# Feed-forward columns of seven products: another order of bank taking, one more copy by ScalarE

## What was changed

Bank `b` is taken before `e`. TensorE no longer waits for `b` to be free ahead of product 1; ScalarE does, ahead of its copy of product 1 into `b`. After product 7 ScalarE copies `b` into a new slot `u3`, and product 4 waits for this copy; before, it waited for VectorE's addition of `b` to `p5`. VectorE's addition now takes `u3` and `p5`, both in SBUF, and stands ahead of its work on product 3. A column takes five `Tm` slots of the ring, where it took four. The step on a row of the modulation weights (`mod_step`) goes from the turn of product 6 to that of product 7 on VectorE.

```diff
@@ TensorE, seven @@
-                b = {"a": take("o", name, "a", columns=half), "e": take("o", name, "e", columns=half),
-                     "b": take("o", name, "b", over=half)}
-                after = {6: ("spread", name), 7: ("copied", name), 2: ("spread", name), 3: ("kept", name), 4: ("two", name)}
+                b = {"a": take("o", name, "a", columns=half), "b": take("o", name, "b", over=half),
+                     "e": take("o", name, "e", columns=half)}
+                S.put(b["b"][1], "over", name)
+                after = {6: ("spread", name), 7: ("copied", name), 2: ("spread", name), 3: ("kept", name), 4: ("third", name)}
...
                     if x.m == 1:
                         freed(b["a"][1])
-                        freed(b["b"][1])
                     elif x.m == 5:
                         freed(b["e"][1])
@@ ScalarE, seven @@
                     if x.m == 1:
                         w.wait_ge(*at("full", name, 1))
+                        before = get("over", name)
+                        if before and before[-1] is not None:
+                            w.wait_ge(*at(*before))
                         act(product("b"), product("a"), ACT.Copy).then_inc(*done(("spread", name)))
...
+                    elif x.m == 7:
+                        tmp("seven", name, "u3")
+                        w.wait_ge(*at("full", name, 7))
+                        act(slot("u3"), product("b"), ACT.Copy).then_inc(*done(("third", name)))
@@ VectorE, seven @@
                     elif m == 6:
                         tmp("seven", name, "u")
-                        mod_step(1)
...
                     elif m == 7:
-                        w.wait_ge(*at("full", name, 7))
-                        w.wait_ge(*at("kept", name))
-                        add("p5", slot("p5"), product("b"), ("two", name))
+                        tmp("seven", name, "u3")
+                        mod_step(1)
                     elif m == 3:
+                        w.wait_ge(*at("third", name))
+                        add("u3", slot("u3"), slot("p5"), ("tmp", "seven", name, "p5"))
                         w.wait_ge(*at("full", name, 3))
...
-                        left[:] = [lambda: gated("a2", "p5"), lambda: low("a2", 1, ("g", N, part, f))]
+                        left[:] = [lambda: gated("a2", "u3"), lambda: low("a2", 1, ("g", N, part, f))]
```

## The computation

```
D_MODEL = 1024; SEQ = 512; CTX_LEN = 256
D_FF_2 = ((8 * D_MODEL // 3 + 255) // 256) * 256

def swiglu(h, w1, w2):
    a, b = jnp.split(h @ w1, 2, axis=-1)
    return (jax.nn.silu(a) * b) @ w2

def ffn_sublayer(x, m, i, g, w1, w2):
    return x + HALF_STEP * m[:, 3 * i + 2, None] * swiglu(mod_norm(x, m, i, g), w1, w2)

x = ffn_sublayer(x, m, 0, norm_g[l, 0], ffn_w_in[l, 0], ffn_w_out[l, 0])
xc = ffn_sublayer(xc, mc, 0, norm_g[l, 0], ffn_w_in[l, 0], ffn_w_out[l, 0])
```

## Baseline

| | before |
|---|---|
| time, median of 3 runs | 3427.7 us (3425.59 to 3430.38) |
| profiled execution: time, span | 3428.72 us, 3426.9 us |
| PE busy | 3257.5 us, 95% |
| DVE busy | 2447.2 us, 71% |
| ACT busy | 1400.9 us, 41% |
| POOL busy | 747.2 us, 22% |
| chain that ended last | PE 70%, DVE 19%, ACT 6%, issue 2%, DMA 2% |
| PE L1411, idle before it | 62.0 us |

### Profiler output for the unedited kernel

One profiled execution on the slowest core, in us unless ns is written; L12 is line 12 of the kernel. 1 busy time (PEld: TensorE's weight loads), 2 busy tenths in 40 slices (PEclk: granted clock), 3 DMA queues, 4 the chain that ended last, 5 costly groups with the idle time before them and its releaser, 6 DMA issues.

```text
span 3426.9 us, 47477 instructions
## 1 busy us (share of the span) xinstructions
PE 3257.5 (95%) x18726; PEld 2920.6 (85%) x18726; DVE 2447.2 (71%) x4437; ACT 1400.9 (41%) x2577; POOL 747.2 (22%) x761
## 2 busy tenths in 40 slices
PE   7989999999999999999999999999999999999998
PEld 6788778888988898987888999988999977788887
DVE  5576578888777777576787767786766765677777
ACT  4475543324333334345433333443333443544444
POOL 0100011113321120301141222142221213033332
PEclk9999999999999999999999999999999999999999
DMA  5201255563233333532223333322433343122332
GB/s 166 68 19 50 81 173 187 162 187 118 74 111 108 108 93 112 149 97 65 70 63 110 103 110 107 93 74 80 123 108 117 90 124 91 50 72 89 96 92 84
DMA packets 381328, 348.99 MB, mean 102 GB/s; under 512 B 16833, under 2 KB 337729, under 8 KB 380593
## 3 DMA queue, kind: packets, MB, share of 16 engines
q1 hardware_dynamic: 337088, 250.74, 24.2%
q0 software_dynamic: 17232, 46.84, 4.5%
q10 hardware_dynamic: 26784, 48.37, 4.5%
HBM read 339.60 MB, written 2.10 MB: 100 GB/s over the span
## 4 chain that ended last, share of the span: by engine, by line
PE 70%; DVE 19%; ACT 6%; issue 2%; DMA 2%; POOL 0%; DVEq 0%; ACTq 0%; POOLq 0%
PE ps L831 45%; PE ps L1411 8%; PE ps L1412 8%; PE ps L1413 8%; DVE lob L2411 4%; ACT hib L1626 2%; DVE lob L2409 2%; DVE X L2594 2%; PE ps L834 1%; DVE Tm L3052 1%; DVE Tm L2533 1%; DVE MRa L2437 1%; ACT Tm L1626 1%; ACT Hh L1626 1%; DMA MRa<-in_w_mod_t 1%
## 5 line engine op out<-in xcount | busy, mean ns | idle before, releaser
L1626 ACT ACTIVATE hib<-rawb 128x512 fp32r<-128x512 f32 (+2 forms) x627 | 519.3, 834 | 663.8 <-PE ps L831 494.4
L2409 DVE TENSOR_TENSOR lob<-rawb,hib 128x1024 fp32r<-128x1024 f32 (+2 forms) x323 | 396.0, 1230 | 303.0 <-ACT hib L1626 301.2
L831 PE MATMUL ps<-Hh,hib 128*128 128x512 f32 (+1 forms) x1456 | 534.7, 367 | 12.4 <-DVE Hl L2544 5.9
L831 PE MATMUL ps<-Hl,hib 128*128 128x512 f32 (+1 forms) x1456 | 524.7, 360 | 0.0
L831 PE MATMUL ps<-Hh,lob 128*128 128x512 f32 (+1 forms) x1456 | 524.1, 360 | 0.0
L1411 PE MATMUL ps<-Hh,hib 128*128 128x384 f32 (+1 forms) x1216 | 399.2, 328 | 62.0 <-DVE Tm L3052 31.1
L1413 PE MATMUL ps<-Hh,lob 128*128 128x384 f32 (+1 forms) x1216 | 397.1, 327 | 0.0
L1412 PE MATMUL ps<-Hl,hib 128*128 128x384 f32 (+1 forms) x1216 | 396.8, 326 | 0.0
L831 PEld LDWEIGHTS ps<-Hh,hib 128*128 128x128 f32 x1456 | 280.5, 193 | 62.8 <-DVE Hl L2544 10.9
L2411 DVE TENSOR_TENSOR lob<-rawb,hib 128x512 fp32r<-128x512 f32 x304 | 286.3, 947 | 64.6 <-ACT hib L1626 62.0
L831 PEld LDWEIGHTS ps<-Hh,lob 128*128 128x128 f32 x1456 | 280.1, 192 | 40.9
(11 more groups left out here) (337 smaller groups left out, 7250.9 us busy)
## 6 DMA issues: line engine op xcount, KB each, us to landing
rawb<-in_ffn_w_in SPq DMA_DIRECT2D x152, 512.0 KB, 3.8
rawb<-in_ffn_w_out SPq DMA_DIRECT2D x76, 512.0 KB, 3.5
rawb<-in_w_in SPq DMA_DIRECT2D x74, 512.0 KB, 3.7
rawb<-in_w_ff SPq DMA_DIRECT2D x64, 512.0 KB, 3.7
MRa<-in_w_mod_t ACTq DMA_DIRECT2D x117, 256.0 KB, 3.2
MR<-in_w_mod_t POOLq DMA_DIRECT2D x112, 256.0 KB, 3.5
MRb<-in_w_mod_t ACTq DMA_DIRECT2D x59, 256.0 KB, 3.1
rawb<-in_w_out SPq DMA_DIRECT2D x28, 512.0 KB, 3.5
```

Source lines behind the costliest of these rows:

```text
L831: return e.matmul(out, lhsT, rhs, start=start, stop=stop)
L1626: return e.activation(out, src, f, **k)
L2409: e.tensor_tensor(lob_of(x.chunk), raw_of(x.chunk), hib_of(x.chunk), ALU.subtract).then_inc(*done(("lo", x.u)))
```

## Measured

The edit saved 1.6% of the run time.

The changed kernel takes 3372.81 us (3369.57 to 3376.22, 4 runs) where the kernel before takes 3429.04 us: a ratio of 0.9836 (95% interval 0.9819 to 0.9853), 56 us less. The forecast was 3400 us and 28 us less: the direction was right, the size half of what came.

The account below looks back on a forecast made before the run. In the seven-product columns TensorE runs almost without a gap, so only its own waits were taken to count: 22 + 15 - 9 = 28 us gained, for a predicted 3400 us, between 3382 and 3421.

Parts of the forecast that it names:

- the first kind of wait: TensorE's 22 waits for VectorE's additions, ahead of product 4 in seven-product columns: some 22 of 31.1 us expected back.
- the second: TensorE's 10 waits at the start of a part for additions into X: half counted, 15 of 30.8 us.
- waits that come back: Later copies of product 1 (5.5 us, may double) and VectorE's lag before product 6 or at part ends: 9 us together.
- The way to the other side: Moved VectorE addition stretched in most columns, losing 0.25 us in each of 152: 3445 us; slower by over 0.2%, chance 0.07.

## Review

### Why the forecast was right in direction and half in size

The kernel became 56 us faster (3429 to 3373 us), twice the 28 us that were forecast, and so fell below the range of 3382 to 3421 us. The main cause: TensorE, busy for 95% of the span, lost two kinds of wait in the seven-product columns, 31.1 us before product 4 and 30.8 us at the start of a part. Some of this came back at a later gate, so the waits in the columns fell by 36 us in all (71 to 35); and the same 18726 matmuls took 20 us less busy time, most of it because TensorE no longer fell to its lower clock behind the waits. Both parts of the change are needed: with the order of the banks changed alone the kernel is 17 us faster, with the rest of the change alone 18 us.

The forecast was a sum: 22 us for the first kind of wait, 15 us for the second, less 9 us of waits that come back, 28 us. The step that failed was to price a wait by TensorE's idle time alone. Of the 28 us that the sum missed, 20 are busy time, which it put at nothing. The other 8 are its three terms, each mis-sized: 31 for 22, 31 for 15, and 25 to 26 for 9. That these three errors leave only 8 us together is luck.

**The wait before product 4: the place right, the sizes not.** The prediction put ScalarE's copy in the place of VectorE's late addition and let 22 of 31.1 us come back at once, the rest as waits further on. All 31.1 us went. VectorE's lag did come back further on, before product 6 as named, but larger than allowed for: the waits for ScalarE's copy of product 1, which stands behind VectorE's multiplication through ScalarE's order, rose from 5.5 to 30.7 us. The prediction allowed 9 us for everything of this kind; it was 25.

**The wait at the start of a part: mis-sized, half for the whole.** The prediction counted half of 30.8 us, because the additions into X get no faster. All of it went. What it did not ask is which bank b had been. In the three feed-forwards where x and the context go together, b is chosen among banks whose last writer filled at least 384 columns, and the results of a part come in the order X, X, context, context; the context ones fill 256 columns. After two X banks, b could only be one of the next X pair, and this pair's addition came 5.5 us after the pair ahead of it, behind two context additions and other work. Here VectorE's timeline before the change (start, duration, instruction):

```profile
881.66 1.40 DVE L2594 SCALAR_TENSOR_TENSOR X<-ps,CF,X 128x512 f32<-128x512 f32 x2
882.98 0.86 DVE L2594 SCALAR_TENSOR_TENSOR C<-ps,CF,C 128x256 f32<-128x256 f32 x2
...
887.17 1.40 DVE L2594 SCALAR_TENSOR_TENSOR X<-ps,CF,X 128x512 f32<-128x512 f32 x2
```

TensorE stood until 888.06 us, when the first of the later pair was done. Taken second, b is one of the earlier pair. That the place in the list did it, and not the wait's move to ScalarE, was shown: with TensorE waiting for b again, but b second, the kernel has the changed kernel's time (3371.7 against 3369.4 us on one chip) and no wait for X.

**What the sum left out: the clock behind a wait.** The prediction counted waits by their idle time alone. But the matmuls behind a wait of 4.32 us at the start of a part were soon 0.32 us apart, against 0.17 us elsewhere in the columns, and the granted clock of the 12 us from 884 to 896 us was 0.72. Here they are, before the change (start, duration, instruction, idle before):

```profile
888.06 0.66 PE L1411 MATMUL ps<-Hh,hib 128*128 128x384 f32 x1 [4.32 <-DVE X L2594]
888.52 0.52 PE L1412 MATMUL ps<-Hl,hib 128*128 128x384 f32 x1
888.84 0.52 PE L1413 MATMUL ps<-Hh,lob 128*128 128x384 f32 x1
889.16 0.52 PE L1411 MATMUL ps<-Hh,hib 128*128 128x384 f32 x1
```

The changed kernel shows 1.00 in the same stretch:

```profile
884.00:896.00 12.00, 12.00 (x72) 12.00 (x71) 11.37 (x16) 6.56 (x13) 5.55 (x4) 1.00 0.29 82
```

By the trace's records of the granted clock, TensorE spent 140 us at half clock before and 107 us after (86 us when the changed kernel ran again). Most of this lies outside the columns and varies from execution to execution; inside them it is 44.4 us before and 6.8 us after (3.4 us when it ran again). At a spacing of 0.32 in place of 0.17 us nearly half of the difference is lost time, an estimate of 18 us, and that is most of the 21 us of busy time that went in the columns. That the clock is a cost of its own was shown by filling nine waits at part starts with matmuls whose product is thrown away: the kernel got 13 us faster (ratio 0.9963, 0.9948 to 0.9977) though TensorE still waited for the same additions, and the time at half clock in the columns fell from 44.4 to 10.2 us. The Trainium skill (TensorE: Matmul & The Clock Gate, Part 1: The HAM clock gate) says that the low clock is the default and that activity lifts it; the filled stretches agree, with a granted clock of 1.00 where it had been 0.72 and 0.86. Its section "HAM oscillation — how this bites in real kernels" puts the loss at half of the time at the low clock; by that, the 38 us fewer in the columns are an estimate of 19 us, beside the measured 21 us.

**A third part that was not priced: the row step.** The prediction named the moved step on a row of modulation weights nowhere in its sum. With the step put back alone the kernel takes 3381 us: 12 to 15 us of the gain lost by the ratios to the kernel before, 7.6 us by the two traces. One turn later the row has more often landed: VectorE's waits for these rows fell from 51.6 us (35.6 and 16.0 for the two buffers) to 20.2 us, and with the step put back they are 44.1 us. VectorE is then less late at what TensorE waits for: the waits in the columns are 35 us with the step moved, 40 with it put back.

**Why the parts give more together than one by one.** With the order of the banks alone, TensorE arrives earlier at product 4 and waits there for the same late VectorE: that wait grew from 31.1 to 47.1 us. With the rest of the change alone the waits at the start of a part stay at 31.1 us, and the low clock behind them too. By rows: waits in the columns 71 us before, 59 and 57 with one part, 35 with both; busy time of TensorE less by 10.5 and 12.6 with one part, by 20.1 with both. The row step does not explain it, since without it the two together still give 43 us. With both, the next gate is ScalarE's copy before product 6 of the next column; that VectorE catches up in part until then is a reading of these waits, not shown by a run of its own.

**The way to the other side did not come.** The prediction feared that the moved addition, which now has both operands in SBUF, would be stretched to 1668 ns and make VectorE the limit, for a time of 3445 us. All 76 moved additions took 409 to 553 ns, and VectorE's busy time is the same (2447.2 and 2448.8 us). But the fear was not put to the test: none of them ran while GpSimd was busy, and every stretched instruction on these slots did. The 13 multiplications of the changed kernel that took over 700 ns, and all 17 such instructions of the kernel before, overlap with busy GpSimd in the trace; of the other multiplications after only 12 of 139 do. The longest of them and the GpSimd instruction beside it:

```profile
2304.18 1.65 DVE L3059 TENSOR_TENSOR Tm<-Tm 128x384 f32<-128x384 f32 x1
```

```profile
2304.13 1.29 POOL L3477 TENSOR_TENSOR SUMa<-rawb 128x512 f32<-128x512 f32 x1 [7.53 <-DMA rawb<-in_ffn_w_in]
```

The overlap is read from the traces and was not isolated by a run. The fear also counted 152 columns, where there are 76; and a loss of 0.25 us in each of 152, less gains of half its size, gives 3447 us and not 3445.

What stays open is how the 13 us by which the filled waits helped divide between the clock at the part starts and the waits for VectorE's additions, which were 28.0 there against 31.1 us. That the rows' later use alone explains what the row step is worth was read from the waits, and the step was not moved by itself in the kernel before. Some 3 us of the fall in busy time are not explained by the clock.

### What to carry to other kernels

Count a wait of the matmul engine with the clock behind it: compare the start distance of the first matmuls after it with that of the others, and add what they lose. Ask for each wait on a buffer which position in its list the buffer has and what stands between on the engine that gives it back; another order can end the wait whole, not by a share. Two gates in a row that wait for one late engine are worth less one by one than together, so price them together, and look for what makes that engine late, such as a wait for a transfer in the middle of its order.

### What was not expected of the hardware

TensorE's lower level may set in only after the engine has begun to work again, and the length of one wait does not tell whether it does. In the kernel with the order of the banks changed alone, the matmuls behind a wait of 2.90 us first start 0.25 and then 0.17 us apart, the spacing elsewhere in the columns, and only with the fifth do they go to 0.32 us (start, duration, instruction, idle before):

```profile
2053.75 0.41 PE L1411 MATMUL ps<-Hh,hib 128*128 128x384 f32 x1 [2.90 <-DVE Tm L3055]
2054.00 0.33 PE L1412 MATMUL ps<-Hl,hib 128*128 128x384 f32 x1
2054.17 0.33 PE L1413 MATMUL ps<-Hh,lob 128*128 128x384 f32 x1
2054.34 0.45 PE L1411 MATMUL ps<-Hh,hib 128*128 128x384 f32 x1
2054.59 0.53 PE L1412 MATMUL ps<-Hl,hib 128*128 128x384 f32 x1
2054.91 0.53 PE L1413 MATMUL ps<-Hh,lob 128*128 128x384 f32 x1
```

Behind a longer wait of the kernel before, 3.16 us at 986 us, there is none of it: the stretch keeps a granted clock of 1.00. The wait's end, then the stretch:

```profile
986.16 0.41 PE L1411 MATMUL ps<-Hh,hib 128*128 128x384 f32 x1 [3.16 <-DVE X L2594]
986.41 0.34 PE L1412 MATMUL ps<-Hl,hib 128*128 128x384 f32 x1
...
983.00:995.00 12.00, 8.84 (x52) 8.87 (x52) 9.81 (x16) 4.41 (x9) 5.49 (x4) 1.00 0.29 86
```
